# A hybrid attention and expert layer on one core: four copies moved ahead of a rounding step on ScalarE, and one megabyte of expert 29 loaded in sixteen transfers of eight partitions

## The chip, the core and the metric

The kernel runs on one core of a Trainium2 chip. Its engines are TensorE (PE, with its weight loads as PEld), VectorE (DVE), ScalarE (ACT), GpSimd (POOL) and SyncE (SP, which here issues the large loads), and 16 DMA engines carry what the queues hold. The metric is the time of one execution on the device in microseconds, less being better. Beside it stands the span, the part of an execution that the profiler records.

## The reference, cut to what is computed

One layer over 256 tokens of width 1024: three mixers on one combined input projection, a gated merge, an output projection, then a mixture of 32 experts of which each token uses four. All in float32.

```python
h = rms_norm(x, g_mix[l])
parts = jnp.split(h @ w_in[l], IN_OFFSETS, axis=-1)
o_nsa = nsa_mixer(...)                     # on q_a, k_c, v_c, k_s, v_s, k_w, v_w
o_fox = fox_mixer(...)                     # on q_f, k_f, v_f
o_mem = memory_mixer(heads(q_m, MEM_HEADS, MEM_HEAD_DIM), rms_norm(mem, g_mem[l]), w_mem_kv[l])
merged = (g_nsa * (o_nsa @ w_branch_nsa[l])
          + g_fox * (o_fox @ w_branch_fox[l])
          + g_mem_br * (o_mem @ w_branch_mem[l]))
x = x + merged @ w_out[l]
x = x + moe_ffn(rms_norm(x, g_ffn[l]), w_router[l], b_router[l], w_gate_up[l], ...)
# moe_ffn, for each of 32 experts e and the tokens routed to it:
#   gu  = xt @ w_gate_up[e] + b_gate_up[e]           w_gate_up[e] is 1024 x 2048
#   act = (u + 1.0) * g * jax.nn.sigmoid(SWIGLU_ALPHA * g)
#   out = act @ w_down[e] + b_down[e]                w_down[e] is 1024 x 1024
return rms_norm(x, g_final)
```

The weights of the experts alone are 32 x 12 MB, that is 403 MB of the 450 MB that the kernel moves.

## The kernel before, in words

**First part, projections and mixers.** The projection weights come in "streams" of up to 512 columns (`streams`, L339: `q_a`, `kvc_kvs`, `kvw_gl_fl`, `v_f`, `m_k`, ...). A product in full precision is made of three products of rounded numbers, so each stream is split into a rounded high part and a low part. ACT writes the high part (`high_of(i)`, L726, four instructions a stream), DVE the low part (`low_of(i)`, L1086), and PE then multiplies (L1643 to L1645). Ahead of that, PE transposes the input rows as they came (the "raw" rows, into four banks of `ps`, numbers 4 to 7) and the normalised rows (L1625); ACT copies the four raw transposes out of `ps` (L755, `raw_xT`, an `xn` buffer in the profile; semaphore `raw_copied`). Later PE puts the transposes of the memory's rows into the same four banks (L1625 again, `memrows`, an `extra` buffer in the profile) and waits for `raw_copied` to reach 4 before it does. On PE the order is: stream 0 (`q_a`), transposes of the memory's rows, stream 1 (`kvc_kvs`). On ACT it is: square roots of the row norms (L715), `high_of(1)`, the four raw copies, `high_of(2)`, then high parts of the memory's transposes (L733). Each engine takes its instructions in program order.

**Second part, experts.** An expert's weights are six blocks of 2 MB, each 128 partitions by 4096 numbers: four of gate and up, two of down. Blocks lie in eight slots (parts of `ring` and `extra`). SP loads them through one queue, in the order of use, and before each load it waits on `ring_used` until PE has finished with the slot's earlier block. Most are loaded as pairs (`whole_load`, L580, 4 MB). For the last experts `last_blocks` loads single blocks (`half_load`, L577), and the very last block of expert 31 as two transfers of 1 MB (L642), the second of which has its own semaphore `last_full`. A load of 2 MB raises `slot_full` of its slot by 16, and PE waits for that before it uses the block. PE's products are L2107 for gate and up, L2148 for down (`down`, four steps `r` of 512 KB a block), and L2058 adds an expert's output to the tokens. The loads can run ahead of PE by as many blocks as there are free slots.

`down` takes an optional argument `pieces`. With it, step `r == 2` waits for `last_full` as well, so that the first half of the block can be used before the second has arrived. Only the last block of expert 31 uses it.

Of the kernel before, what the change touches and what calls it, by code (L numbers as in the profile page):

```python
# [31 lines left out]
P = 128  # L32
HD = 64
CAP = 64
GE = 4
# [6 lines left out]
def hybrid_layer(nc, rope, x, mem, g_mix, w_in, b_forget, b_merge, nsa_pe_k, nsa_w1_k, nsa_w2_k, nsa_pe_v,  # L42
# [3 lines left out]
    KC = D // P  # L46
    TB = T // P
    NE = w_gate_up.shape[1]
# [12 lines left out]
    SLOTS = 8  # L61
# [8 lines left out]
    with ExitStack() as ctx:  # L70
# [10 lines left out]
        def sem(name):  # L81
            return ctx.enter_context(nc.semaphore(name))
# [224 lines left out]
        spare_full = sem("spare_full")  # L307
        slot_full = [sem(f"slot_full{i}") for i in range(SLOTS)]
        rows_low = sem("rows_low")
        ring_used, last_full = sem("ring_used"), sem("last_full")  # L310
        sel_ready, gather_done, xt_ready, sg_ready = (sem(n) for n in (
            "sel_ready", "gather_done", "xt_ready", "sg_ready"))
        one_hot_ready = sem("one_hot_ready")
# [71 lines left out]
        def place_of(pos):  # L385
            return quads[pos // 2][:, 4096 * (pos % 2):4096 * (pos % 2) + 4096]
# [8 lines left out]
        def closes(q, j):  # L395

            return isinstance(q, int) and 2 * GE * q + j >= NE - 2
# [47 lines left out]
        def down_place(level, q, j, s):  # L445

            if closes(q, j):
                return closing_arrival(level, BLOCKS * (2 * GE * q + j) + 2 + s)
            return arrival(level, q, j, down_turn(j, s))

        def last_down_place(level, s):

            return closing_arrival(level, BLOCKS * NE - 2 + s)
# [63 lines left out]
        def _(sp):  # L517
# [57 lines left out]
            def half_load(e, s, pos):  # L575
                src = rows_of_block(e, s // 2)[:, 4096 * (s % 2):4096 * (s % 2) + 4096]
                sp.dma_start(place_of(pos), src).then_inc(slot_full[pos], 16)  # L577

            def whole_load(e, i, quad):
                sp.dma_start(quads[quad % 4], rows_of_block(e, i)).then_inc(slot_full[2 * (quad % 4)], 16)  # L580

# [22 lines left out]
            rows = w_gate_up[0, 0].rearrange("(s p k) n -> p s k n", p=P, k=4)[:, 1]  # L604
# [20 lines left out]
            def last_blocks(level):  # L625

                freed = BLOCKS * NE * level - SLOTS + 1
                for e in (NE - 2, NE - 1):
                    first = BLOCKS * e - 2
                    for s in range(4):  # L630
                        sp.wait_ge(ring_used, freed + first + s)
                        half_load(e, s, (first + s) % SLOTS)
                    for s in range(2):
                        sp.wait_ge(ring_used, freed + first + 4 + s)
                        half_load(e - 1, KC // 2 + s, (first + 4 + s) % SLOTS)
                sp.wait_ge(ring_used, freed + first + 6)
                half_load(NE - 1, KC // 2, 6)
                sp.wait_ge(ring_used, freed + first + 7)
                rows, place = rows_of_block(NE - 1, 2), place_of(7)
                for k, full in enumerate((slot_full[7], last_full)):  # L640
                    cols = slice(2048 * k, 2048 * k + 2048)
                    sp.dma_start(place[:, cols], rows[:, 4096 + 2048 * k:6144 + 2048 * k]).then_inc(full, 16)  # L642
# [67 lines left out]
        def _(a):  # L710
# [7 lines left out]
            def high_of(i):  # L718

                arrived(a, streams[i][0])  # L720
                if streams[i][0] == "kvw_gl_fl":
                    a.wait_ge(forget_in, 16)
                if i >= 2:
                    a.wait_ge(group_used, i - 1)
                for _, raw, high, _ in pieces_of(i):
                    a.activation(high, raw, ACT.Copy).then_inc(w_high_ready, 1)  # L726
# [21 lines left out]
            a.wait_ge(mem_in, 16)  # L748
            for b in range(TB):
                square_root_of(memrows, b, 2 + b, attn[:, 0:D], b + 3)  # L750
            high_of(1)
            for b in range(TB):
                for half in range(2):
                    a.wait_ge(raw_done, 2 * b + half + 1)
                    a.activation(raw_xT[:, 4 * half:4 * half + 4, P * b:P * b + P],  # L755
                                 ps[:, 4 + 2 * b + half, :].rearrange("p (c t) -> p c t", c=4), ACT.Copy
                                 ).then_inc(raw_copied, 1)
            high_of(2)
            for t in range(4, 8):
                high_of_hT(mT, mT_high, t)  # L760
# [856 lines left out]
        def _(t):  # L1617
# [11 lines left out]
            for b in range(TB):  # L1629
                t.wait_ge(x_in[b], 16)  # L1630
                for half in range(2):
                    for c in range(4):
                        first = 512 * half + P * c
# [85 lines left out]
            def branch_tile(m):  # L1719
# [29 lines left out]
                if j == KC - 1:  # L1749
# [3 lines left out]
            pieces = iter([("gate", m, half) for m in range(MT) for half in range(2)]  # L1753
                          + [("branch", m, 0) for m in range(nsa0, fox0)])
# [83 lines left out]
            for b in range(TB):  # L1838
                for h in range(NH):
                    g, r = h // REP, h % REP  # L1840
# [295 lines left out]
                    i = t.transpose(ps[:, 4, P * b:P * b + P], SG[:, b, :], ident[:])  # L2136
                i.then_inc(st_done, 1)

            def down(s, arrival, pieces=None):
                w, pos, turn = arrival  # L2140
                t.wait_ge(slot_full[pos], 16 * turn)
                for r in range(4):
                    if pieces is not None and r == 2:
                        t.wait_ge(last_full, 16 * pieces)
                    lhs = actT[:, P * r + 64 * s:P * r + 64 * s + 64]
                    for h in range(2):
                        half = slice(64 * h, 64 * h + 64)
                        i = mm(ps[half, 5, :], lhs, w[:, 1024 * r + 512 * h:1024 * r + 512 * h + 512],  # L2148
                               start=s == 0 and r == 0, stop=s == 1 and r == 3)
                i.then_inc(ring_used, 1)  # L2150

            def item(level, q, j):
                e, g = 2 * GE * q + j, 2 * q + j // GE
                n = NE * level + e
                quarters = GATHERS * level + 4 * g
                opening, start = opens(level, q, j), isinstance(q, int) and q == 0
                gate_up(level, q, j)
                if not (start and j == 0) and not last_expert(q, j):
                    act_transposed(n - 1)
                if opening and j:  # L2160
                    t.wait_ge(xt_ready, 4 + SECOND_GROUP[j])
                    gather(level, 1, SECOND_GROUP[j])
                elif not opening and not closes(q, j):
                    t.wait_ge(xt_ready, quarters + 4 + j % GE)
                    gather(level, g + 1, j % GE)
                if opening and j == 1:
                    t.wait_ge(route_step, 12)
                    for b in range(TB):
                        i = t.transpose(ps[0:NE, 4, T + P * b:T + P * b + P], gtab[:, b, :], ident[:])
                    i.then_inc(gT_done, 1)  # L2170
                if not (start and j == 0):
                    selection_transposed(n - 1)
                    t.wait_ge(actT_copied, n)
                    for s in range(2):
                        down(s, down_place(level, q, j, s))

            def experts(level):
                if not isinstance(level, int):
                    t.wait_ge(xt_ready, GATHERS * level)
                    t.wait_ge(added, 2 * NE * level)  # L2180
                most = None
                if isinstance(level, int):
                    gather_first()
                else:
                    for quarter in range(4):
                        gather(level, 0, quarter, 2 + quarter)
                for j in range(2 * GE - 2):
                    item(level, 0, j)
                if isinstance(level, int):
                    most = t.value_load(cnti[0:1, 0:1], min_val=0, max_val=T)  # L2190
                with t.Fori(1, PAIRS) as q:
                    for j in range(-2, 2 * GE - 2):
                        item(level, q, j)
                item(level, PAIRS - 1, 2 * GE - 2)
                item(level, PAIRS - 1, 2 * GE - 1)
                last = NE * level + NE - 1
                act_transposed(last)
                t.wait_ge(out_copied, last)
                t.wait_ge(st_copied, last)
                t.wait_ge(added, 2 * last - 2)  # L2200
                scatter(0)
                scatter(1, 0)
                selection_transposed(last)
                t.wait_ge(actT_copied, last + 1)
                down(0, last_down_place(level, 0))
                down(1, last_down_place(level, 1), level + 1)
                t.wait_ge(out_copied, last + 1)
                t.wait_ge(st_copied, last + 1)
                t.wait_ge(added, 2 * last)
                scatter(0)  # L2210
                scatter(1, 0)
                return most
# [36 lines left out]
```

## Time and profile before

| | us |
|---|---|
| median of 3 runs | 1254.47 (1253.77 to 1255.57) |
| the profiled execution, its own time | 1253.8 |
| its span | 1252.1 |
| PE busy in the span | 1148.2 (92%) |
| PEld, DVE, ACT, POOL busy | 580.1, 410.2, 249.7, 6.1 |
| bytes moved | 450.75 MB, mean 360 GB/s |

The span is 1.7 us shorter than the same execution's time, and the rest lies outside the record. Stages by the clock of the trace: projections, mixers and merge to about 320 us, the stream of expert weights from there to about 1237 us, and the last expert's output, the final norm and the store behind that. PE is busy in nearly all of the first part; in the second both PE and the DMA engines show high shares, and which of them waits for the other has to be read from the waits.

### The profile page before, as it was taken

How to read it: one execution, taken by the hardware profiler on the slowest of the kernel's cores; microseconds unless marked ns; L12 is line 12 of the kernel's file. 1: busy time of each engine (PE TensorE's matmuls, PEld its weight loads, DVE VectorE, ACT ScalarE, POOL GpSimd, SP SyncE). 2: the span in 40 equal slices, each digit the busy share in tenths (PEclk: the TensorE clock that was granted, in tenths of full speed). 3: DMA queues.
4: the chain of work that ended last, by engine and by line, in shares of the span. 5: the costliest groups of instructions: out<-in, count | busy, mean ns of one | idle time of the engine just before them, and what ended most of it. 6: DMA issues, size and time to landing. Idle time of an engine off the chain costs nothing.

```text
span 1252.1 us, 15273 instructions
## 1 busy us (share of the span) xinstructions
PE 1148.2 (92%) x6224; PEld 580.1 (46%) x6224; DVE 410.2 (33%) x761; ACT 249.7 (20%) x500; POOL 6.1 (0%) x25
## 2 busy tenths in 40 slices
PE   7999999999999999988988898889889889888996
PEld 6889888989633333333333333333333333333332
DVE  7742456577422223222222222222222222222213
ACT  6543455654300001000000000001000000000002
POOL 1000000000000000000000000000000000000000
PEclk9999999999999999999999999999999999999999
DMA  9744532228999999999999999999999999999994
GB/s 324 231 134 155 182 136 94 109 93 338 379 414 434 431 433 431 430 432 435 431 429 430 433 434 431 428 430 435 435 431 427 432 433 433 431 432 432 426 427 169
DMA packets 45579, 450.75 MB, mean 360 GB/s; under 512 B 10148, under 2 KB 11460, under 8 KB 30692
## 3 DMA queue, kind: packets, MB, share of 16 engines
q1 hardware_dynamic: 45508, 449.71, 86.4%
q8 instruction: 56, 0.92, 0.3%
q14 instruction: 15, 0.12, 0.0%
HBM read 448.64 MB, written 1.05 MB: 359 GB/s over the span
## 4 chain that ended last, share of the span: by engine, by line
PE 54%; DMA 41%; DVE 2%; issue 1%; ACT 1%; SPq 0%; DVEq 0%; ACTq 0%
DMA ring<-in_w_gate_up 22%; PE ps L2107 18%; DMA extra<-in_w_gate_up 12%; PE ps L2148 9%; PE ps L1643 5%; PE ps L1645 5%; PE ps L1644 5%; PE ps L2058 3%; DMA ring<-in_w_down 3%; DMA extra<-in_w_down 2%; DMA ring<-in_w_in 1%; PE ps L1746 1%; PE ps L2130 1%; PE ps L1898 1%; PE ps L1886 1%
## 5 line engine op out<-in xcount | busy, mean ns | idle before, releaser
L1483 DVE TENSOR_TENSOR xs<-ps,xs 128x1024 f32<-128x1024 f32 x64 | 78.2, 1224 | 539.5 <-PE ps L2058 539.5
L2107 PE MATMUL ps<-ring,hT 128*64 128x512 f32 x768 | 177.8, 602 | 29.5 <-DMA ring<-in_w_gate_up 28.1
L2107 PE MATMUL ps<-ring,mT 128*64 128x512 f32 x768 | 179.4, 606 | 24.3 <-DMA ring<-in_w_gate_up 21.4
L2148 PE MATMUL ps<-ring,early 128*64 128x512 f32 x768 | 170.5, 595 | 3.8 <-DMA ring<-in_w_down 3.3
L1006 ACT ACTIVATE early<-ps 128x512 f32<-128x512 f32 x32 | 19.1, 598 | 603.0 <-PE ps L2130 602.9
L2107 PEld LDWEIGHTS ps<-ring,hT 128*64 128x64 f32 x768 | 54.5, 137 | 142.3 <-issue 122.7
L2107 PEld LDWEIGHTS ps<-ring,mT 128*64 128x64 f32 x768 | 54.6, 138 | 138.7 <-issue 128.9
L2148 PEld LDWEIGHTS ps<-ring,early 128*64 128x64 f32 x768 | 53.3, 137 | 104.0 <-issue 99.9
L1643 PE MATMUL ps<-hT_high,ring_high 128*128 128x256 f32 x288 | 84.3, 293 | 1.2 <-PE ps L1645 0.9
L1644 PE MATMUL ps<-hT_low,ring_high 128*128 128x256 f32 x288 | 82.1, 285 | 0.0
L1645 PE MATMUL ps<-hT_high,ring_low 128*128 128x256 f32 x288 | 82.1, 285 | 0.0
L2058 PE MATMUL ps<-early,qT 64*128 64x512 f32 x256 | 73.7, 639 | 0.7 <-ACT early L1002 0.7
L1517 DVE TENSOR_SCALAR early<-ps 128x512 f32<-128x512 f32 x32 | 22.1, 692 | 155.6 <-PE ps L2107 155.6
L2107 PE MATMUL ps<-extra,mT 128*64 128x512 f32 x256 | 59.0, 597 | 8.2 <-DMA extra<-in_w_gate_up 8.2
L2107 PE MATMUL ps<-extra,hT 128*64 128x512 f32 x240 | 55.3, 597 | 9.4 <-DMA extra<-in_w_gate_up 9.4
L1002 ACT ACTIVATE early<-ps 128x512 f32<-128x512 f32 x32 | 19.1, 597 | 214.9 <-PE ps L2148 214.9
L2148 PE MATMUL ps<-extra,early 128*64 128x512 f32 x256 | 56.7, 595 | 1.2 <-DMA extra<-in_w_down 1.2
L1643 PEld LDWEIGHTS ps<-hT_high,ring_high 128*128 128x128 f32 x288 | 55.8, 194 | 2.2 <-issue 2.1
L1644 PEld LDWEIGHTS ps<-hT_low,ring_high 128*128 128x128 f32 x288 | 55.8, 194 | 0.1
L1645 PEld LDWEIGHTS ps<-hT_high,ring_low 128*128 128x128 f32 x288 | 55.8, 194 | 0.0
L1086 DVE TENSOR_TENSOR ring_low<-ring,ring_high 128x1024 fp32r<-128x1024 f32 (+1 forms) x36 | 40.0, 1167 | 16.2 <-ACT ring_high L726 16.1
L2058 PEld LDWEIGHTS ps<-early,qT 64*128 64x128 f32 x256 | 20.1, 184 | 52.5 <-issue 50.7
(339 smaller groups left out, 1342.5 us busy)
## 6 DMA issues: line engine op xcount, KB each, us to landing
ring<-in_w_gate_up SPq DMA_DIRECT2D x39, 4096.0 KB, 30.2
ring<-in_w_down SPq DMA_DIRECT2D x19, 4096.0 KB, 29.8
extra<-in_w_gate_up SPq DMA_DIRECT2D x13, 4096.0 KB, 30.2
ring<-in_w_gate_up SPq DMA_DIRECT2D x18, 2048.0 KB, 14.7
extra<-in_w_down SPq DMA_DIRECT2D x7, 4096.0 KB, 29.7
ring<-in_w_in SPq DMA_DIRECT2D x11, 2048.0 KB, 8.2
ring<-in_w_down SPq DMA_DIRECT2D x9, 2048.0 KB, 30.6
extra<-in_w_gate_up SPq DMA_DIRECT2D x5, 2048.0 KB, 15.5
```

Of the source, the lines that this page charges most:

```text
L1002: a.activation(oE, ps[:, 5, :], ACT.Copy).then_inc(out_copied, 1)
L1006: a.activation(actT, ps[:, 3, :], ACT.Copy).then_inc(actT_copied, 1)
L1086: v.tensor_tensor(low, raw, high.bitcast(F32), ALU.subtract).then_inc(w_low_ready, 1)
L1483: v.tensor_tensor(xs[:, b, :], ps[:, bank:bank + 2, :].rearrange("p h n -> p (h n)"), xs[:, b, :], ALU.add).then_inc(signal, 1)
L1517: v.tensor_scalar(gm.rearrange("p (k n) -> p k n", k=2), gu[:, :, :, 0], LIMIT, None, ALU.min).then_inc(g_clamped, 1)
L1643: mm(dst, stationary[0], moving[0], start=start, stop=False)
L1644: mm(dst, stationary[0], moving[1], start=False, stop=False)
L1645: return mm(dst, stationary[1], moving[0], start=False, stop=stop)
L1746: i = mm(bank, w[:, c, P * j:P * j + P], oT[:, row + c, :], start=c == 0, stop=c == 3)
L2058: i = mm(ps[:, bank + h, :], ST[half, b, :], oE[half, :], start=not bias, stop=True)
L2107: i = mm(ps[half, k, :], x_of[:, c, :], every_other(block, h), start=c == 0, stop=c == KC - 1)
L2148: i = mm(ps[half, 5, :], lhs, w[:, 1024 * r + 512 * h:1024 * r + 512 * h + 512], start=s == 0 and r == 0, stop=s == 1 and r == 3)
```

## The change

There are two parts. **On ACT**, `high_of(1)` now stands behind the four raw copies, which were behind it. **On SP**, the first down block of expert 29 (the block with `s == 0`, loaded in `last_blocks` when `e == NE - 2`) is no longer one transfer of 2 MB. `narrow_load` loads its first 2048 columns as one transfer of 1 MB and its last 2048 columns as 16 transfers, each 8 partitions by 2048 numbers, 64 KB. Each of these raises the new semaphore `narrow_full` by 16, up to 256. PE's `down` for this block waits for `narrow_full` ahead of step `r == 2`. The call for the very last block is written in the new form of `down` and waits for the same value as before.

```diff
@@ SP @@
+            def narrow_load(e, pos):
+
+                rows, place = rows_of_block(e, 2), place_of(pos)
+                sp.dma_start(place[:, 0:2048], rows[:, 0:2048]).then_inc(slot_full[pos], 16)
+                for p in range(0, P, 8):
+                    sp.dma_start(place[p:p + 8, 2048:4096], rows[p:p + 8, 2048:4096]).then_inc(narrow_full, 16)
+
...
                     for s in range(2):
                         sp.wait_ge(ring_used, freed + first + 4 + s)
-                        half_load(e - 1, KC // 2 + s, (first + 4 + s) % SLOTS)
+                        if e == NE - 2 and s == 0:
+                            narrow_load(e - 1, (first + 4) % SLOTS)
+                        else:
+                            half_load(e - 1, KC // 2 + s, (first + 4 + s) % SLOTS)
@@ ACT @@
-            high_of(1)
             for b in range(TB):
                 for half in range(2):
                     a.wait_ge(raw_done, 2 * b + half + 1)
                     a.activation(raw_xT[:, 4 * half:4 * half + 4, P * b:P * b + P],
                                  ps[:, 4 + 2 * b + half, :].rearrange("p (c t) -> p c t", c=4), ACT.Copy
                                  ).then_inc(raw_copied, 1)
+            high_of(1)
             high_of(2)
@@ PE @@
-            def down(s, arrival, pieces=None):
+            def down(s, arrival, second=None, count=0):
                 w, pos, turn = arrival
                 t.wait_ge(slot_full[pos], 16 * turn)
                 for r in range(4):
-                    if pieces is not None and r == 2:
-                        t.wait_ge(last_full, 16 * pieces)
+                    if second is not None and r == 2:
+                        t.wait_ge(second, count)
...
                     for s in range(2):
-                        down(s, down_place(level, q, j, s))
+                        if closes(q, j) and j == 2 * GE - 2 and s == 0:
+                            down(s, down_place(level, q, j, s), narrow_full, 256 * (level + 1))
+                        else:
+                            down(s, down_place(level, q, j, s))
...
-                down(1, last_down_place(level, 1), level + 1)
+                down(1, last_down_place(level, 1), last_full, 16 * (level + 1))
```

ACT near 20 us, before (`stats` are the row norms, `ring` and `ring_high` the stream's weights, `xn<-ps` the raw copies):

```order
L713 ACTIVATE attn,stats<-extra 128x1024
L715 ACTIVATE stats<-stats,eps 128x1
L726 ACTIVATE ring_high<-ring 128x1024 x4
L755 ACTIVATE xn<-ps 128x4x128 x4
L726 ACTIVATE ring_high<-ring 128x576 x4
L733 ACTIVATE mT_high<-mT 128x4x128 x4
```

and in the changed kernel:

```order
L723 ACTIVATE attn,stats<-extra 128x1024
L725 ACTIVATE stats<-stats,eps 128x1
L764 ACTIVATE xn<-ps 128x4x128 x4
L736 ACTIVATE ring_high<-ring 128x1024 x4
L736 ACTIVATE ring_high<-ring 128x576 x4
L743 ACTIVATE mT_high<-mT 128x4x128 x4
```

The four raw copies have changed places with the four roundings of stream 1; all else keeps its order, with lines 7 to 10 further down.

SP from about 1143 us on, before. The rows are gate and up of expert 30 (four blocks), down of 29 (two), gate and up of 31 (two in `extra`, two in `ring`), down of 30 with the first block of 31 (three), and the last block of 31 in two pieces.

```order
L577 DMA ring<-in_w_gate_up 128x4096 x4
L577 DMA ring<-in_w_down 128x4096 x2
L577 DMA extra<-in_w_gate_up 128x4096 x2
L577 DMA ring<-in_w_gate_up 128x4096 x2
L577 DMA ring<-in_w_down 128x4096 x3
L642 DMA ring<-in_w_down 128x2048 x2
```

and in the changed kernel:

```order
L577 DMA ring<-in_w_gate_up 128x4096 x4
L582 DMA ring<-in_w_down 128x2048
L584 DMA ring<-in_w_down 8x2048 x16
L577 DMA ring<-in_w_down 128x4096
L577 DMA extra<-in_w_gate_up 128x4096 x2
L577 DMA ring<-in_w_gate_up 128x4096 x2
L577 DMA ring<-in_w_down 128x4096 x3
L652 DMA ring<-in_w_down 128x2048 x2
```

One instruction has become 17 for the same bytes; nothing else on SP has moved.

## Rows read from the trace of the kernel before

**Rows 1.** The page, part 3, queues: packets, MB, share of 16 engines.

```profile
q8 instruction: 56, 0.92, 0.3%
```

**Rows 2.** Busy time by stretch: us, PE, PEld, DVE, ACT, POOL, clock, DMA share, GB/s.

```profile
60.00:120.00 60.00, 58.94 (x438) 55.11 (x437) 25.73 (x29) 27.39 (x42) 0.00 (x0) 1.00 0.51 157
...
540.00:1228.00 688.00, 614.16 (x2868) 218.29 (x2866) 153.60 (x249) 49.63 (x95) 0.00 (x0) 0.99 1.00 431
```

**Rows 3.** What PE waited for, 1100 us to the end: us, times, longest.

```profile
PE ps L2107 <- DMA ring<-in_w_gate_up: 7.1, 5, 1.9
PE ps L2107 <- DMA extra<-in_w_gate_up: 2.6, 2, 1.3
PE ps L2148 <- DMA ring<-in_w_down: 2.6, 3, 1.1
```

**Rows 4.** PE's timeline, tail: start, length, operation, [idle before and releaser].

```profile
1198.41 3.65 PE L2148 MATMUL ps<-ring,early 128*64 128x512 f32 x16 [0.54 <-DMA ring<-in_w_down]
1203.34 3.65 PE L2107 MATMUL ps<-extra,mT 128*64 128x512 f32 x16 [1.28 <-DMA extra<-in_w_gate_up]
...
1213.08 3.65 PE L2107 MATMUL ps<-ring,mT 128*64 128x512 f32 x16 [0.58 <-DMA ring<-in_w_gate_up]
...
1227.66 3.65 PE L2148 MATMUL ps<-ring,early 128*64 128x512 f32 x16 [1.15 <-DMA ring<-in_w_down]
...
1234.30 7.09 PE L2148 MATMUL ps<-ring,early 128*64 128x512 f32 x32
```

**Rows 5.** The same view as Rows 2, single microseconds at the end of the stream.

```profile
1224.00:1227.00 3.00, 2.51 (x12) 0.69 (x8) 0.99 (x3) 0.00 (x0) 0.00 (x0) 1.00 1.00 421
1227.00:1228.00 1.00, 0.34 (x2) 0.20 (x4) 0.00 (x0) 0.00 (x0) 0.00 (x0) 1.00 0.75 320
1228.00:1229.00 1.00, 1.00 (x7) 0.29 (x5) 0.00 (x0) 0.00 (x0) 0.00 (x0) 1.00 0.58 246
...
1232.00:1233.00 1.00, 0.99 (x6) 0.52 (x8) 0.00 (x0) 0.60 (x1) 0.00 (x0) 1.00 0.55 229
1233.00:1234.00 1.00, 1.00 (x7) 0.24 (x4) 0.81 (x1) 0.00 (x0) 0.00 (x0) 1.00 0.22 90
```

**Rows 6.** ACT's timeline near 20 us, columns as in Rows 4.

```profile
18.38 0.29 ACT L715 ACTIVATE stats<-stats,eps 128x1 f32<-128x1 f32 x1
20.64 3.91 ACT L726 ACTIVATE ring_high<-ring 128x1024 fp32r<-128x1024 f32 x4 [1.97 <-DMA ring<-in_w_in]
24.45 2.03 ACT L755 ACTIVATE xn<-ps 128x512 f32<-128x512 f32 x4
```

**Rows 7.** PE's and DVE's timelines at the same place.

```profile
26.54 2.04 PE L1625 MATMUL ps<-ident,extra 128*128 128x128 f32 x16 [1.59 <-ACT xn L755]
28.34 0.47 PE L1643 MATMUL ps<-ring_high,hT_high 128*128 128x512 f32 x1
...
21.74 4.63 DVE L1086 TENSOR_TENSOR ring_low<-ring,ring_high 128x1024 fp32r<-128x1024 f32 x4 [1.27 <-ACT ring_high L726]
```

**Rows 8.** What PE waited for, 14 to 330 us, columns as in Rows 3.

```profile
PE ps L1643 <- PE ps L1645: 1.2, 4, 0.3
PE ps L1882 <- ACT pcT L877: 1.1, 1, 1.1
```

**Rows 9.** SP's timeline (its issues), then issues 1140 to 1252 us: KB, median us to landing.

```profile
24.98 0.32 SPq L541 DMA_DIRECT2D bmrow<-in_g_ffn  x1
...
20.14 0.55 SPq L568 DMA_DIRECT2D ring<-in_w_in  x1
...
ring<-in_w_down SPq DMA_DIRECT2D x5, 2048.0 KB, 33.7
out<-xs SPq DMA_DIRECT2D x2, 256.0 KB, 2.5
```

**Rows 10.** As Rows 2: a stretch of 4 MB loads, one of 2 MB loads.

```profile
1000.00:1100.00 100.00, 87.25 (x410) 30.46 (x408) 21.41 (x35) 6.89 (x13) 0.00 (x0) 1.00 1.00 431
1150.00:1200.00 50.00, 47.00 (x222) 16.83 (x220) 12.08 (x19) 3.49 (x7) 0.00 (x0) 1.00 1.00 428
```

More of the change, by code:

```diff
@@ L309, in hybrid_layer @@
         rows_low = sem("rows_low")
-        ring_used, last_full = sem("ring_used"), sem("last_full")
+        ring_used, last_full, narrow_full = sem("ring_used"), sem("last_full"), sem("narrow_full")
         sel_ready, gather_done, xt_ready, sg_ready = (sem(n) for n in (
```

## The prediction

> **What bounds the kernel now.** I read the stage table first, then PE's waits, then the end of the stream by single microseconds. Two stages have two bounds. In the first part the DMA engines are half idle and PE is busy for 58.94 of 60 us [rows 2], so time is won there only by PE starting a product sooner. In the expert part the DMA share is 1.00 for 688 us at 431 GB/s, while PE is busy for 614.16 [rows 2]. PE waits for blocks: from 1100 us to the end 7.1 + 2.6 + 2.6 = 12.3 us [rows 3]. The reader is to see there that nearly every wait names a DMA, and in PE's timeline that the waits recur from block to block up to 1227.66 [rows 4]. A stage with full engines is made shorter only by fewer bytes, or by dealing the same bytes better among the 16 engines.
>
> The deal is not even at the end. The share is 1.00 up to 1227, falls to 0.75, 0.58 and stays near one half to 1233 (0.55), then drops to 0.22 [rows 5]. So about eight engines have nothing left at about 1227.5 while the other eight carry on to about 1233. A block is on all 16 and counts as landed when the last engine is done, so PE sees the late eight all along. A likely source is the queue of instruction fetches: 56 packets that take 0.3% of 16 engines' span [rows 1], which is 0.003 x 16 x 1252 = 60 us of one engine. Dealt to eight engines alone that is 7.5 us each, which fits a lag of 5.5 us; dealt to all 16 it would be 3.8 each and there would be no step. I take the step as measured and this source as probable.
>
> **Part A, the raw copies first.** PE stands still for 1.59 us ahead of the memory rows' transposes at 26.54, and the releaser is ACT's raw copy [rows 7]. On ACT the four copies take 2.03 us from 24.45, because `high_of(1)`, 3.91 us from 20.64, is ahead of them; and ACT itself was idle for 1.97 us before that, waiting for the stream's DMA, from 18.67 on [rows 6]. The raw transposes were written at the kernel's start, so the copies fit that hole: 18.67 + 2.03 = 20.70, against 20.64 when the weights arrive. `high_of(1)` is 0.06 us late, which costs nothing: DVE's low parts then end at 21.74 + 4.63 + 0.06 = 26.43 [rows 7], in four pieces of which PE needs the first alone to begin. PE's side: the products of stream 0 end at 26.54 - 1.59 = 24.95. It would go on after the gap that PE shows each time it hands over a group of banks, 0.3 us by four rows that read 1.2 us in 4 times [rows 8]. The transposes then start at 25.25, and stream 1 after 28.34 - 26.54 = 1.80 us more, at 27.05, with its low parts all there at 26.43. Gain 1.59 - 0.30 = **1.3 us**. Bounds: 1.6 if there is no gap, 0 if it is taken up later. Does it last? DVE is not moved (its ropes start when the low parts end), and could become what PE waits for. But PE's waits from 14 to 330 us are few and short: besides that 1.59, hand-overs of 0.3 and one of 1.1 for `pcT`, whose producer itself follows PE [rows 8]. A DVE or ACT that held PE by a clock of its own would show as a longer wait somewhere in these 300 us, and so I let the gain pass into the expert stream, whose loads wait for slots that PE frees.
>
> **Part B, one megabyte in narrow transfers.** It removes one issue of 2 MB and adds 17; bytes and destination are the same. Its effect hangs on which engines an eight-partition transfer is dealt to. A megabyte over 16 engines is 65.5 KB each, and an engine moves 431/16 = 26.9 GB/s [rows 2], so it is 2.43 us of every engine's time. Put on eight engines alone, the other eight have 2.43 us less to do and these eight 2.43 us more. If the eight that gain are the late ones, every block behind it lands 2.4 us sooner, and the early eight finish at 1227.5 + 2.4 = 1229.9, still ahead of 1233 - 2.4 = 1230.6 [rows 5]. One megabyte is thus nearly the amount that levels the two halves; their lead of 5.5 us is used up as 2 x 2.43 = 4.9.
>
> Which eight it is no view before the change says; this is the choice in my sum that the rows carry least. The step says that there are two groups of eight, and that an eight-partition transfer should be on eight engines or fewer. I take it that it falls on the early eight, as a judgement: the fetches would be dealt to engines of their own choice, and narrow loads of the first part (one of eight partitions is in [rows 9]) have not made the early eight late. The Trainium skill ("DMA: Bandwidth & Descriptors", section "Why a DMA increments its semaphore by 16 and not by 1") has the number of engines as the largest number up to 16 that divides the slowest dimension, here 8, and says that a transfer issued from SP takes the lowest-numbered ones; the step in the DMA share agrees with a split into eight and eight, but no row here says which of them the low numbers are.
>
> Can PE take the gain? The narrow block is the first down block of 29; the second starts at 1198.41. PE is held before the first one by ACT, not by a DMA, so it can move up only as far as its own waits for blocks behind that: 0.54 at 1198.41, 1.28 at 1203.34, 0.58 at 1213.08 [rows 4]. Their sum is 2.40, so by 1213 PE has all of the 2.4 us, and from there on (1.15 at 1227.66) it follows the blocks again. After 1234.30 only PE's own work stands there, 7.09 us and what depends on it, so the end moves by the same. **2.4 us.**
>
> The costs. SP issues 17 instead of one: an eight-partition issue took 0.32 us, a load of 128 partitions 0.55 us [rows 9], so 16 x 0.32 to 16 x 0.55 = 5.1 to 8.8 us. Behind them in SP's queue are all later loads, and PE waits for those. But they are far ahead: from issue to landing a block takes 33.7 us [rows 9], some six blocks of 4.9 us, so the queue has a stock of over 25 us and 8.8 is hidden; without that cover it would cost up to 8.8. PE's added wait is ahead of step 2 of the block; behind it stand the rest of that block and all else of PE. Its megabyte is issued before seven further blocks and on engines that are 5 us ahead, so it ends by about the time at which the block landed before: 0. The price of a transfer of its own on the DMA side: 4 MB loads run at 431 and 2 MB loads at 428 GB/s [rows 10]; per extra transfer that is 4.9 x 3/431 = 0.03 us, for 16 transfers 0.5 us, on the early half, where it is hidden. The upper end is a small transfer that is alone: 2.5 us for 256 KB [rows 9], of which 0.6 us is the data at 431 GB/s; 16 x 1.9 = 30 us if nothing overlapped. I take the lower end, since the row of queued loads is nearer to this place than a store into an empty queue.
>
> **Sum.** -1.3 - 2.4 = -3.7 us on the profiled execution's own 1253.8: 1250.1. That execution is 0.7 us under the median of the runs, 1254.47, and on the median it is **1250.8**.
>
> **Rivals.** *R1, the narrow megabyte is on the late eight.* Then each of these has 2.43 us more and every block behind lands later: -1.3 + 2.4 = +1.1, 1255.6, slower than before. It decides as soon as more than half of the narrow bytes lie on late engines. For it: no row names the engines, and the step looks the same either way. Against it: those narrow loads of the first part, which should then have added to the lag, though their bytes are few. That is a weak reason, and the weight of R1 beside the forecast is the least certain number here. *R2, the narrow transfers are spread evenly over all 16 in turn,* or the lag follows the halves (engines that are late because of traffic that moves with the load). Then B is worth nothing: 1254.47 - 1.3 = 1253.2. For it: the fetches as the source are only inferred. *R3, A is taken up again* by DVE, which is busy from 21.74 on and not moved: B alone, 1252.1. For it: A's gain is small and the part that follows has 300 us in which to lose it; against it, the short list of waits [rows 8]. *R4, small transfers do not overlap.* With the 1.9 us each, 30 us on the early half, less its lead of 5.5 us: +24, less A, some 1277. It decides when the 16 take over 5.5 + 2.4 us more than their bytes, that is 0.5 us each. Against it: 0.03 a transfer at 2 MB. The Trainium skill ("DMA: Bandwidth & Descriptors", section "Rules for kernel authors") says that below 64 KB one pays mostly overhead, and its table has 0.95 us for 64 KB and 6.15 for 1 MB; 16 x 0.95 - 6.15 would be 9 us more, one after another, which is an estimate by that page. The narrow transfers have just 64 KB, and the trace has none of that size in the stream to check it by.
>
> **How the numbers follow.** Forecast 0.66, R1 0.12, R2 0.09, R3 0.08, R4 0.05. The forecast's own range is 1249.4 (gap of 0, runs 1 us lower) to 1252.0 (half of A, or a fifth of B, lost, and runs higher). The range should leave out no more than 0.2: from 1249.4 up to 1253.4 it takes in R3 and R2 and leaves out R1 and R4, 0.17. About 0.2%, or 2.5 us, is what a measurement of this kernel can tell from no change. Faster by over that means under 1252.0: 0.61 of the forecast and 0.03 of R3, 0.64. Within: the rest of the forecast, R3, R2 and R1, 0.31. Slower: R4, 0.05.
>
> **What would show it.** *A:* the transposes of the memory's rows with 0.3 us of idle before them instead of 1.59, and the first expert product some 1.3 us earlier. *B:* the stretch at one half of the DMA share shrinks from 5.5 us to under 1, and the last block starts 3.7 us earlier in all. Under R1 that stretch grows to about 10 us; under R2 it stays at 5.5; under R4 the share falls below 1.00 soon after 1165. *SP:* 16 issues of 0.3 to 0.55 us, and no wait of PE for a block of over 2 us behind them. The prediction is wrong above all if the eight engines of a narrow transfer are not the early eight.

## The result, and the profile after

| | before | changed |
|---|---|---|
| median of 6 runs, us | 1254.78 | 1259.52 |
| lowest and highest | 1252.26 to 1255.57 | 1257.97 to 1262.34 |
| ratio to before, 95% interval | | 1.0047 (1.0033 to 1.0060) |

The changed kernel is slower by 4.7 us where 3.7 us less had been forecast. It is outside the range, and on the other side of zero.

**The start** did what it should. ACT's timeline of the changed kernel near 20 us (columns as in Rows 4):

```profile
18.75 2.04 ACT L764 ACTIVATE xn<-ps 128x512 f32<-128x512 f32 x4
20.79 3.90 ACT L736 ACTIVATE ring_high<-ring 128x1024 fp32r<-128x1024 f32 x4
25.65 2.41 ACT L736 ACTIVATE ring_high<-ring 128x576 fp32r<-128x576 f32 x4 [0.96 <-PEq L1674]
```

and PE's:

```profile
25.74 2.01 PE L1635 MATMUL ps<-ident,extra 128*128 128x128 f32 x16 [0.30 <-PE ps L1655]
```

The copies lie in ACT's old hole, and PE's idle time is 0.30 us where it was 1.59 [rows 7], just the hand-over gap foreseen.

**The tail** did not. What PE waited for from 1100 us to the end (columns as in Rows 3):

```profile
PE ps L2117 <- DMA ring<-in_w_gate_up: 8.8, 5, 3.1
PE ps L2158 <- DMA ring<-in_w_down: 8.0, 4, 4.2
PE ps L2117 <- DMA extra<-in_w_gate_up: 1.4, 1, 1.4
```

The waits for down blocks have grown from 2.6 to 8.0 us. Busy time by stretch of the changed kernel (columns as in Rows 2), around the narrow transfers:

```profile
1170.00:1178.00 8.00, 8.00 (x40) 2.44 (x36) 1.30 (x2) 0.60 (x1) 0.00 (x0) 1.00 1.00 425
1178.00:1188.00 10.00, 6.89 (x34) 1.90 (x30) 1.76 (x4) 0.00 (x0) 0.00 (x0) 1.00 1.02 263
1188.00:1198.00 10.00, 6.91 (x34) 2.72 (x34) 2.67 (x4) 1.39 (x3) 0.00 (x0) 1.00 1.02 306
1198.00:1208.00 10.00, 6.61 (x20) 1.77 (x22) 0.00 (x0) 0.00 (x0) 0.00 (x0) 0.66 1.00 419
```

This is the finding of the whole case: for 20 us the DMA engines are as busy as ever, share 1.02, and move 263 and 306 GB/s in place of 431. Busy here can only mean that a packet is under way, not that it moves at full speed. What is missing is (431 - 263 + 431 - 306) x 10 us = 2.9 MB, or 6.8 us of stream.

PE's timeline of the changed kernel, from the last whole down block ahead of that to the last block of all (two 16-row groups run together as x32):

```profile
1135.94 7.09 PE L2158 MATMUL ps<-ring,early 128*64 128x512 f32 x32
...
1193.44 1.94 PE L2158 MATMUL ps<-ring,early 128*64 128x512 f32 x8 [0.47 <-ACT early L1016]
1199.62 2.85 PE L2158 MATMUL ps<-ring,early 128*64 128x512 f32 x8 [4.25 <-DMA ring<-in_w_down]
1204.24 5.17 PE L2158 MATMUL ps<-ring,early 128*64 128x512 f32 x16 [1.77 <-DMA ring<-in_w_down]
...
1233.53 3.65 PE L2158 MATMUL ps<-ring,early 128*64 128x512 f32 x16 [1.16 <-DMA ring<-in_w_down]
...
1240.17 7.09 PE L2158 MATMUL ps<-ring,early 128*64 128x512 f32 x32
```

PE takes up the first half of the split block at 1193.44 and then stands 4.25 us for the narrow half.

**A measure for the tail.** The same group stands in the kernel before at

```profile
1139.39 7.09 PE L2148 MATMUL ps<-ring,early 128*64 128x512 f32 x32
```

and its last one at 1234.30 [rows 4]. Between these two starts the same work lies in each kernel, and the distance is free of what the first 1135 us of a single execution happened to bring (the first start lies between 1134.65 and 1140.05 in the executions shown). It is 1234.30 - 1139.39 = 94.9 us before and 1240.17 - 1135.94 = 104.2 after: the tail is 9.3 us longer. I use this distance, "the tail", beside the medians below.

**SP's** timeline of the changed kernel, the issues of the split block and the one behind it:

```profile
1159.46 0.33 SPq L582 DMA_DIRECT2D ring<-in_w_down  x1
1159.83 6.06 SPq L584 DMA_DIRECT2D ring<-in_w_down  x16
1165.94 1.15 SPq L577 DMA_DIRECT2D ring<-in_w_down  x1
```

6.06 us for 16 issues, inside the 5.1 to 8.8 foreseen, and hidden: the DMA share behind it stays at 1.

### The profile page after: what moved, and what is told of

It is laid out like the page before. It is cut to its first block, busy times and chain, and to the rows that moved or that the text cites. A ratio compares the mean times of both kernels' runs of the same rounds, so it can differ in the third digit from the quotient of the medians.

```text
span 1257.9 us, 15289 instructions
## 1 busy us (share of the span) xinstructions
PE 1149.8 (91%) x6224; PEld 579.0 (46%) x6224; DVE 410.1 (33%) x761; ACT 250.0 (20%) x500; POOL 5.6 (0%) x25
## 4 chain that ended last, share of the span: by engine, by line
PE 54%; DMA 40%; DVE 3%; ACT 1%; issue 1%; SPq 0%; DVEq 0%; ACTq 0%
DMA ring<-in_w_gate_up 27%; PE ps L2117 18%; DMA extra<-in_w_gate_up 10%; PE ps L2158 9%; PE ps L1653 5%; PE ps L1655 5%; PE ps L1654 5%; DMA ring<-in_w_down 3%; PE ps L2068 3%; PE ps L1756 1%; PE ps L2140 1%; PE ps L1908 1%; PE ps L1896 1%; DVE ring_low L1096 1%; PE ps L1939 1%
## 5 line engine op out<-in xcount | busy, mean ns | idle before, releaser
L2158 PE MATMUL ps<-ring,early 128*64 128x512 f32 x768 | 173.2, 603 | 8.7 <-DMA ring<-in_w_down 8.0
L2068 PEld LDWEIGHTS ps<-early,qT 64*128 64x128 f32 x256 | 20.1, 184 | 52.5 <-issue 50.7
```

The costliest lines, as they stand in the source:

```text
L2068: i = mm(ps[:, bank + h, :], ST[half, b, :], oE[half, :], start=not bias, stop=True)
```

## The experiments

Each kernel is the changed one but for the edit shown. Where only added lines are shown, they stand in place of the loop of 16, and the count that PE waits for is fitted to them. Ratios are to the kernel before, run on the same chip in the same session; its medians there were 1253.06 (`a_alone`, `one_mb`, `b_alone`, `step4`), 1253.72 (`halves`, `low8`, `high8`, `cols16`) and 1253.14 (`halves_src`, `low_only`, `without`, `split30`). A time "over" or "under" the kernel before is the difference from that median. The ratio is worked out on its own and can differ from it by up to 1.5 us, so neither is read finer than its interval.

| run | second megabyte of the block | median, us | ratio (95%) | tail, us | GB/s 1175 to 1200 |
|---|---|---|---|---|---|
| `a_alone` | block undivided, one transfer of 2 MB | 1251.27 | 0.9988 (0.9979 to 0.9997) | 94.9 | 429 |
| `one_mb` | one transfer | 1250.44 | 0.9986 (0.9976 to 0.9997) | 95.1 | 429 |
| `b_alone` | narrow, neighbours; ACT as before | 1261.55 | 1.0079 (1.0063 to 1.0095) | 103.5 | 287 |
| changed | narrow, neighbours | 1259.52 | 1.0047 (1.0033 to 1.0060) | 104.2 | 308 |
| `step4` | narrow, four apart | 1258.86 | 1.0058 (1.0043 to 1.0072) | 103.8 | 320 |
| `halves` | two of 64 partitions | 1258.25 | 1.0038 (1.0024 to 1.0052) | 104.1 | 287 |
| `halves_src` | same, source rows spread | 1258.84 | 1.0042 (1.0026 to 1.0058) | 102.9 | 313 |
| `low8` | 0-63 narrow, 64-127 one | 1257.02 | 1.0026 (1.0014 to 1.0039) | 99.4 | 343 |
| `high8` | 0-63 one, 64-127 narrow | 1261.49 | 1.0053 (1.0034 to 1.0072) | 104.1 | 290 |
| `cols16` | 16 pieces by columns | 1254.65 | 1.0010 (0.9998 to 1.0021) | 97.9 | 323 |
| `low_only` | 0-63 narrow, rest left out | 1249.50 | 0.9961 (0.9945 to 0.9977) | 94.4 | 428 |
| `without` | left out | 1247.70 | 0.9954 (0.9936 to 0.9972) | 92.6 | 429 |
| `split30` | part A, blocks of expert 30 in two | 1249.32 | 0.9971 (0.9958 to 0.9983) | 93.4 | 428 |

The tail of a single profiled execution and the difference of medians do not agree to the microsecond (9.0 against 7.1 us between `halves` and `one_mb`, each median taken against the kernel before of its own session). They agree in sign and in order of size, and I read no finer than that.

### The two parts apart

`a_alone` is the kernel before with

```diff
-            high_of(1)
             for b in range(TB):
...
+            high_of(1)
             high_of(2)
```

> Part A alone: the raw copies ahead of high_of(1), all loads as before. In the changed kernel PE's idle time ahead of the memory rows' transposes fell from 1.59 to 0.30 us. If that is kept to the end, the time is 1.0 to 1.3 us under the kernel before (about 1253.5). If it is taken up again later, it is the time before, within 0.3 us. If part A were the cause of the loss, it would be 4 us or more over it.

Measured 1.8 us under the kernel before it ran beside (ratio 0.9988, whose interval reaches from 0.4 to 2.6 us). Part A is kept to the end, though how much of it is known no better than that.

`b_alone` is the changed kernel with `high_of(1)` back in its old place.

> Part B alone: the narrow transfers as in the changed kernel, ACT's order as before. Theory: the whole loss is B's, and A gives back 1.0 to 1.3 us of it; so 5.7 to 6.3 us over the kernel before (about 1260.7). Rival: the loss comes from A and B together (another phase of the stream), then it would be under 4 us.

Measured 8.5 us over. The whole loss is part B's, and it is larger than foreseen. Added up, 8.5 - 1.8 = 6.7 stands beside the 4.7 (3.3 to 6.0 in thousandths of 1255, so 4.1 to 7.5 us) that both together cost. The ratios give 9.9 - 1.5 = 8.4, with some 2.3 us to either side.

### Is it the narrow transfers or the split?

```diff
-                for p in range(0, P, 8):
-                    sp.dma_start(place[p:p + 8, 2048:4096], rows[p:p + 8, 2048:4096]).then_inc(narrow_full, 16)
+                sp.dma_start(place[:, 2048:4096], rows[:, 2048:4096]).then_inc(narrow_full, 16)
```

> Both parts, but the second megabyte of the block is one transfer of 128 partitions with its own semaphore, in place of 16 narrow ones. The wait ahead of step 2 and the split in two loads stay. Both theories: as A alone, about 1253.5. If the split block or PE's added wait costs something by itself, it shows here as a time over that.

Measured as A alone, in ratio, in tail and in rate. The split of the block and PE's second wait cost nothing.

### The same 16 transfers, four partitions apart

```diff
+                for p in range(0, P, 32):
+                    for q in range(4):
+                        part = slice(p + q, p + q + 29, 4)
+                        sp.dma_start(place[part, 2048:4096], rows[part, 2048:4096]).then_inc(narrow_full, 16)
```

> Both parts, but each of the 16 narrow transfers takes eight partitions four apart (p, p+4, ..., p+28) in place of eight neighbours. Number, size, rows and issues are the same. Theory P (eight neighbouring partitions have too few entrances of SBUF for eight engines): the stretch of 20 us at 256 to 320 GB/s is gone, and the time is at or under the kernel before: 1250.8 if the late engines are then helped by 2.4 us, 1253.5 (A alone) if it is the entrances and not the engines that are behind. Rival O (every small transfer has its own cost that is not hidden): nothing changes, 4.7 us over the kernel before, 1259.5. Rival L (the narrow bytes lie on the late eight engines): 2.4 us over A alone, 1255.9.

Measured 5.8 us over the kernel before. By its letter this speaks for O and against P, since the loss is all there. But the stretches of this run show where it begins:

```profile
1177.00:1179.00 2.00, 2.00 (x12) 0.57 (x8) 0.73 (x3) 0.00 (x0) 0.00 (x0) 1.00 0.98 414
1179.00:1181.00 2.00, 2.00 (x12) 0.60 (x8) 0.00 (x0) 0.00 (x0) 0.00 (x0) 1.00 1.12 410
1181.00:1183.00 2.00, 2.00 (x10) 0.64 (x10) 0.65 (x1) 0.00 (x0) 0.00 (x0) 1.00 0.97 201
1183.00:1185.00 2.00, 1.17 (x6) 0.14 (x2) 0.67 (x2) 0.00 (x0) 0.00 (x0) 1.00 1.06 217
```

The first narrow transfers land from 1178.6 on, and for some 2.4 us the rate is full. That is the time in which an engine moves eight shares of 8 KB at 26.9 GB/s, so by this estimate the transfers for partitions 0 to 63. Then, with those for 64 to 127, it falls to 201, at the same size, number and issue. In the changed kernel, with neighbours, the rate was down to 262 from 1179 to 1181 already, so the distance between the partitions does count there; but the tails of the two kernels differ by 0.4 us alone. So P had to be mended and not dropped: what counts is less how far apart the partitions of one transfer lie than who else is writing to that part of SBUF.

### Small, or in the wrong place?

`halves` has only two transfers, on all 16 engines:

```diff
+                for p in (0, 64):
+                    sp.dma_start(place[p:p + 64, 2048:4096], rows[p:p + 64, 2048:4096]).then_inc(narrow_full, 16)
```

> Both parts, but the second megabyte is two transfers of 64 neighbouring partitions (0 to 63, 64 to 127), 512 KB each. They are few and large and take all 16 engines. Theory P: each half of the partitions has half of SBUF's entrances, so 512 KB pass at half the rate, 2.4 us in place of 1.2, twice: 2.4 us over A alone, some 1254, and a fall of the rate to about 250 GB/s for 4 to 5 us near 1180. Rival O, and any theory that needs eight engines or small transfers: as A alone, 1251.5.

Its busy time by stretch:

```profile
1176.00:1178.00 2.00, 2.00 (x10) 0.65 (x8) 0.00 (x0) 0.00 (x0) 0.00 (x0) 1.00 0.95 401
1180.00:1188.00 8.00, 6.44 (x30) 1.93 (x28) 1.59 (x4) 0.00 (x0) 0.00 (x0) 1.00 0.98 239
1188.00:1190.00 2.00, 0.79 (x4) 0.00 (x0) 0.29 (x2) 0.00 (x0) 0.00 (x0) 1.00 1.14 393
1190.00:1198.00 8.00, 6.36 (x34) 2.76 (x34) 2.56 (x4) 1.39 (x3) 0.00 (x0) 1.00 1.00 222
```

Two large transfers bring the whole loss (the intervals of the two ratios overlap, and the tails are 104.1 and 104.2). Rival O is out. The rate is about half of 431, as it would be if half of SBUF's entrances stood idle. It falls twice, for 8 us each time, where I had foreseen 4 to 5 us once: the early engines come to the two transfers near 1179, the late ones some 10 us later. That each time others who write to the same half are slowed with them is my reading of the length of the falls. The price is therefore 9.1 us of tail, not the 2.4 foreseen. The Trainium skill ("SBUF — State Buffer", section "Door 1: The DMA port swizzle (why `[64,N]` ≈ `[32,N]`)") says that the speed of a DMA depends on how many of SBUF's 16 ports its partitions reach, and that 0 to 63 reach eight of them and 64 to 127 the other eight; the rate of 239 and 222 GB/s agrees. By the same section eight neighbours reach two ports, and eight partitions four apart reach eight. The first 2 us agree (262 and 410 GB/s from 1179 to 1181); the whole does not show it, as the 16 transfers are completed in 20.1 us in the changed kernel (1179.5 to 1199.6) and in 19.3 in `step4` (1178.6 to 1197.9).

`halves_src` reads other rows into the same partitions (the block's rows are permuted, so its product is another):

```diff
+                    sp.dma_start(place[p:p + 64, 2048:4096], rows[p // 64:P:2, 2048:4096]).then_inc(narrow_full, 16)
```

> As the run with two transfers of 64 partitions, but the first reads the even rows of the block and the second the odd ones, so that the source of each is spread over the whole block in memory as in an ordinary load; the destinations are partitions 0 to 63 and 64 to 127 as there. It leaves the rows of this half block in another order, so its product is another. Theory P (the destination decides): as that run, 4 to 5 us over the kernel before, with the fall to about 250 GB/s. Rival S (neighbouring source rows are slow to read): as A alone, about 1 us under the kernel before.

Its rate:

```profile
1176.00:1178.00 2.00, 2.00 (x12) 0.86 (x10) 0.00 (x0) 0.60 (x1) 0.00 (x0) 1.00 1.00 426
1182.00:1186.00 4.00, 2.32 (x14) 0.61 (x10) 0.51 (x2) 0.00 (x0) 0.00 (x0) 1.00 1.02 236
```

The fall stands with the destinations kept and the sources spread, and the tail is 102.9. Rival S is out; it is where the bytes go.

### Lower half, upper half

`low8` has the eight narrow transfers of `step4` for 0 to 63 and one transfer for 64 to 127; `high8` is its mirror.

```diff
+                for p in range(0, 64, 32):
+                    for q in range(4):
+                        part = slice(p + q, p + q + 29, 4)
+                        sp.dma_start(place[part, 2048:4096], rows[part, 2048:4096]).then_inc(narrow_full, 16)
+                sp.dma_start(place[64:128, 2048:4096], rows[64:128, 2048:4096]).then_inc(narrow_full, 16)
```

> Both parts. The second megabyte is eight narrow transfers (eight partitions four apart) for partitions 0 to 63, and then one transfer of 64 partitions for 64 to 127. In the run with 16 such transfers the first ones passed at the full rate, and the fall began at 1181, after the lower half. Theory P with engine and entrance belonging together in a load of 128 partitions: narrow transfers in the lower half meet nobody, the transfer of 64 costs up to 2.4 us: 0.8 to 2.4 over A alone, 1252.3 to 1254. Rival O: half of the changed kernel's loss, 3 over A alone.

> Both parts, mirrored: one transfer of 64 partitions for 0 to 63, then eight narrow transfers for 64 to 127. Theory P: the eight engines of a narrow transfer write through entrances that other engines are using, and both go at half rate: 2.7 to 5 us over A alone, 1254.2 to 1256.5, and at least 1.5 us over the run with the lower half narrow. Rival O, or any theory that looks at number, size and engines alone: the same time as that run.

Measured 1257.02 and 1261.49, tails of 99.4 and 104.1: equal by number and size of their transfers, and some 4.5 us apart by both, on the side foreseen. The ratios, 1.0026 and 1.0053, have intervals that just overlap, so that the size of the gap is rough. The sizes are larger than foreseen in both. From the tails, one execution each, the pieces can be priced as an estimate, against 95: two transfers of 64 partitions 9.1; one of them with the lower half narrow 4.5; one with the upper half narrow 9.1. If the pieces simply add, narrow transfers in the lower half cost next to nothing there, and those in the upper half as much as a transfer of 64 partitions, 4.5 us for 512 KB. The Trainium skill ("DMA: Bandwidth & Descriptors", section "The descriptor swizzle") has engines 0 to 7 of a 128-partition load writing partitions 0 to 63; with narrow transfers on these same engines the lower half meets nobody and the upper half meets the bulk loads of the others, and the pair of runs agrees.

### Pieces by columns

```diff
+                for c in range(2048, 4096, 128):
+                    sp.dma_start(place[:, c:c + 128], rows[:, c:c + 128]).then_inc(narrow_full, 16)
```

> Both parts, but the 16 transfers of 64 KB are cut by columns: each is 128 partitions by 128 numbers, so that each is spread over all partitions and all 16 engines, in rows of 512 bytes in place of 8 KB. Rival O (every small transfer has a cost of its own that is not hidden): as the changed kernel or more, 6 us over the kernel with part A alone, some 1257.5. Theory P (the partitions that are written at one time decide): no loss beyond what rows of 512 bytes cost, within 1 us of A alone, 1251 to 1252.5.

Measured 0.9 us over the kernel before (its interval takes in zero) and 2.7 over A alone: neither. The reason is another one. SP's timeline:

```profile
1160.84 28.50 SPq L584 DMA_DIRECT2D ring<-in_w_down  x16
```

and the stretch behind it:

```profile
1182.00:1190.00 8.00, 8.00 (x40) 2.52 (x37) 1.47 (x3) 0.00 (x0) 0.00 (x0) 1.00 0.54 182
```

One such issue takes 1.78 us where a narrow one took 0.38. The 28.5 us of SP use up the stock that I had counted on as cover, and the engines run dry: here the share falls to 0.54, while in the narrow runs it stayed at 1. The run doesn't test O, but it shows how a starved queue looks, and that the changed kernel's is not one.

### On which engines do the narrow transfers lie?

`without` drops the second megabyte, `low_only` keeps only partitions 0 to 63 of it (the eight narrow transfers of `low8`). Both leave stale numbers in the rest of that block.

> Both parts, but the second megabyte of the block is not loaded at all, and PE uses what lies in the slot. It is the measure for what one megabyte less is worth: 1 MB at 431 GB/s, 2.4 us under A alone, 1249 on a kernel before of 1253.5. This is also what part B would bring, had it freed the late engines of their share.

> As the run without the second megabyte, but partitions 0 to 63 of it are loaded, by eight narrow transfers (eight partitions four apart), 512 KB that lie on eight engines, 2.4 us for each of these. If these eight are the early ones, they have the time, and the run equals the one without: 2.4 us under A alone. If some or all of the late ones are among them, they are as late as with a full megabyte: as A alone, or up to 1 us over it. The prediction of part B rests on the first.

`without`: the tail is 92.6, 2.3 us under A alone; the ratios say 4.3, with some 2.5 us to either side. A megabyte spared on every engine is worth its 2.4 us, and PE does take it up: from A alone's tail to this one is what part B was to bring. PE's last blocks of `without`:

```profile
1221.20 3.65 PE L2156 MATMUL ps<-ring,early 128*64 128x512 f32 x16 [0.87 <-DMA ring<-in_w_down]
1226.00 3.65 PE L2156 MATMUL ps<-ring,early 128*64 128x512 f32 x16 [1.14 <-DMA ring<-in_w_down]
...
1232.63 7.09 PE L2156 MATMUL ps<-ring,early 128*64 128x512 f32 x32
```

The waits stay as they are and only come earlier, as the prediction had it.

`low_only`: 428 GB/s throughout, so narrow transfers cost no rate where they meet nobody, which is the direct answer to O. Its tail is 94.4: of the 2.3 us only 0.5 are left, though just half a megabyte was loaded. The medians (1249.50 and 1247.70) lean the same way, but their intervals overlap. The semaphore's own events in this trace say why: of the 64 completions of an engine's share (eight transfers, eight engines) 48 come between 1179.6 and 1184.2, and the other 16 between 1186.4 and 1189.2. That is what six early engines and two late ones would give. The end of the changed kernel bears it out. Of the 16 completions of its last load, 14 come between 1229.8 and 1238.6 and the last two at 1242.9 and 1243.3; in the kernel before, eight come between 1227.1 and 1229.5 and eight between 1233.5 and 1237.4.

### A version faster than both

PE's waits ahead of the down blocks of expert 30 were 0.86 and 1.15 us, each for a whole block of which it needs half to begin:

```diff
+            def split_load(e, s, pos):
+
+                rows, place = rows_of_block(e, 2)[:, 4096 * s:4096 * s + 4096], place_of(pos)
+                for k, full in enumerate((slot_full[pos], seconds[s])):
+                    cols = slice(2048 * k, 2048 * k + 2048)
+                    sp.dma_start(place[:, cols], rows[:, cols]).then_inc(full, 16)
...
+                        if e == NE - 1:
+                            split_load(e - 1, s, (first + 4 + s) % SLOTS)
```

> Part A, no narrow transfers, and both down blocks of expert 30 loaded as two megabytes each, the second with its own semaphore, so that PE can begin a block 2.4 us before its end. PE's waits ahead of these two blocks are 0.86 and 1.15 us at 1222.86 and 1227.66 in the kernel before, and behind them it waits no more. Theory: both go but for 0.2 us at the second half of the later block: 1.8 us under A alone, some 3 under the kernel before. Rival: the late halves hold PE instead (PE is at the engines' pace whatever the pieces): as A alone.

PE's timeline of this kernel:

```profile
1219.52 5.37 PE L2159 MATMUL ps<-ring,early 128*64 128x512 f32 x24
1225.32 1.94 PE L2159 MATMUL ps<-ring,early 128*64 128x512 f32 x8 [0.43 <-DMA ring<-in_w_down]
...
1230.26 7.09 PE L2159 MATMUL ps<-ring,early 128*64 128x512 f32 x32
```

Of 2.0 us of waiting 0.43 are left, and the tail is 1.5 us shorter than A alone's. In time it is 1249.32, 3.8 us under the kernel before in the same session. That is the lowest ratio here of a kernel that computes everything, though its interval overlaps those of `a_alone` and `one_mb`.

## Why the prediction was wrong

- **What bounds the tail** (full engines, PE following the blocks) was right. `without` shows it in numbers.
- **Part A** was right: hole, gap of 0.30, and a gain that lasts. 1.3 us foreseen, 1.8 measured with 0.4 to 2.6 as its interval. R3, that DVE takes all of it up, is out by that interval.
- **SP's issues** were right, 6.06 us and hidden.
- **The price of the narrow transfers on the DMA side** was the step that failed. I bounded it by transfers that reach all 128 partitions, took 0.03 us each, and called the bytes "the same". They are, but where in SBUF they are written at one time is not. A narrow transfer has eight completions, so it sends eight engines into eight partitions, and a transfer of 64 partitions sends 16 into half. The engines then show as busy at half the rate. That in an ordinary load every engine keeps to a part of its own is inferred: `low8`, `high8` and `low_only` agree with it, and no view shows it engine by engine. The fall of the rate cost 6.8 us in the changed kernel, by its bytes per microsecond.
- **"The narrow megabyte lies on the early eight"** failed too. I had made one lump of "eight engines are late" and "eight engines carry a narrow transfer" and asked only whether the two sets are the same or opposite. They are mixed, six and two. Two late engines each get 2.4 us more, and a block lands with its last engine. 6.8 + 2.4 = 9.2, beside the 9.3 by which the tail grew, but this sum is an estimate that other runs do not bear out: `b_alone`, with the same transfers, ran at 287 GB/s for 25 us, which is 8.4 us of stream, and its tail grew by 8.6. The loss of rate is the larger part; how much the two late engines add to it in the changed kernel is open. Even without the loss of rate, part B would have brought nothing: `low_only` keeps 0.5 us with half the bytes.
- **The rivals.** R1 had the sign and the mechanism of the second failure, but +1.1 us. R4 had a loss on the DMA side, but for a reason that `low_only` and `halves` rule out: it isn't the transfers' own cost. Its condition was also added up wrongly. The narrow bytes themselves use 2.4 of the early engines' lead of 5.5 us, so 3.1 us more, 0.2 for each transfer, would have done, and not 5.5 + 2.4. The measured loss was in none of the rivals, and 0.05 for "slower" was far too little for a change whose largest term hung on two things that no row showed.
- **The step at the end** is gone, as foreseen, and this shows nothing. In the changed kernel the share goes

```profile
1229.00:1233.00 4.00, 3.38 (x16) 1.04 (x12) 1.82 (x4) 0.15 (x1) 0.00 (x0) 1.00 0.92 385
1234.00:1235.00 1.00, 1.00 (x8) 0.41 (x6) 0.00 (x0) 0.00 (x0) 0.00 (x0) 1.00 0.68 287
1235.00:1236.00 1.00, 1.00 (x8) 0.30 (x6) 0.00 (x0) 0.00 (x0) 0.00 (x0) 1.00 0.51 213
1236.00:1237.00 1.00, 1.00 (x6) 0.14 (x2) 0.00 (x0) 0.00 (x0) 0.00 (x0) 1.00 0.33 139
```

where it had stood at one half for 5.5 us [rows 5]. The engines were levelled, but for two, by making the early ones late.

**What stays open.** Why the late engines are late: the instruction fetches were only inferred and no run varied them. Which engines by number they are. And why two transfers of 64 partitions cost 9.1 us of tail rather than the 2.4 that half the entrances alone would make; that other loads queued around them are slowed as well fits the length of the fall, but is not taken apart.

## What to carry to other kernels

In a full stream, one megabyte cut by partitions cost far more than its bytes: 9 us of tail for two transfers of 64 partitions as for sixteen of eight. Cut by columns into megabytes (`one_mb`, `split30`) it cost nothing that these runs can tell, and let the consumer begin sooner. Read the DMA share together with GB/s: here a share near 1 with the rate halved was crowding (1.02 at 263), and a share near one half in mid-stream a queue that ran dry (0.54 at 182). And before moving load from late engines to early ones, show in the trace which engines the new transfers lie on.

## What was not expected of the hardware

- Two transfers of 64 partitions in a stream at 431 GB/s brought it to 239 and 222 GB/s for 8 us each time, and lengthened the tail by 9.1 us.
- A 64 KB transfer of 128 rows of 512 bytes took SP 1.78 us to issue, one of eight rows of 8 KB 0.38.
- After the waits of 4.25 and 1.77 us PE's 16 products at 1204.24 took 5.17 us in place of 3.65. The granted clock over 1198 to 1208 is 0.66, between its two levels; in `high8`, right after its longest wait (4.62 us), it was at the lower one, 1.2 GHz, for four microseconds:

```profile
1192.00:1196.00 4.00, 3.16 (x8) 1.06 (x10) 0.00 (x0) 0.00 (x0) 0.00 (x0) 0.50 1.02 256
```

In the changed kernel this 1.5 us did not reach the end, since PE waited for a block again at 1218.93.
